# Decode attention over a paged cache: four pages in a step in place of two, both page buffers read by one step

## Chip, cores and metric

One Trainium2 chip, 8 cores, no communication between them. A time is the device time of the slowest core, in microseconds. The kernel computes one layer of a decoder trunk for a prompt of 1024 tokens and for eight sequences that each add 8 tokens to 4096 cached ones. Each core has 128 rows of the prompt and one of the eight sequences.

## What is computed

The part that the change touches is the attention of the new tokens over the cached keys and values (branch A). Cut from the reference:

```python
k_past = cache_k[l, page_table].reshape(n_dec, past_len, A_HEADS, 2, HEAD_DIM)
v_past = cache_v[l, page_table].reshape(n_dec, past_len, A_HEADS, A_V)

def diff_attn_sample(q, k, v, k_past, v_past, lam):
    s_past = jnp.einsum('bqhce,bkhce->bchqk', q, k_past).astype(jnp.float32)
    s_new = jnp.einsum('bqhce,bkhce->bchqk', q, k).astype(jnp.float32)
    s_new = jnp.where(causal, s_new, -jnp.inf)
    p = jax.nn.softmax(jnp.concatenate([s_past, s_new], axis=-1) * ATTN_SCALE, axis=-1)
    a = p[:, 0] - lam * p[:, 1]
    return (jnp.einsum('bhqk,bkhe->bqhe', a[..., :npast], v_past.astype(jnp.float32))
            + jnp.einsum('bhqk,bkhe->bqhe', a[..., npast:], v.astype(jnp.float32)))
```

8 heads times 2 components times 8 tokens are 128 rows of scores, one per partition. A page has 128 positions; its keys are 128 x 1024 floats (512 KB), its values as many. A core reads 32 pages of keys and 32 of values, 33.5 MB.

## The kernel before

The kernel is written engine by engine, with semaphores by hand. `prompt_schedule` (L210) makes one list of steps, and TensorE (PE), ScalarE (ACT) and VectorE (DVE) each walk this list in its order. `prompt` (L400) holds the walks.

The list is a projection of the whole prompt to keys and values, section by section (`k` and `v` products: L968 and L988, three matmuls per 128 rows of the contraction, since each factor is split in a high and a low part), with the attention of the core's own 128 prompt rows beside it (`score` L1015 and L1023, `turn_a` L1029, `values` L1038), and the decode attention spread in between:

- `d_score` g (L1041): scores of the queries against the keys of one step's pages, into one of the two PSUM banks `z_ps` (8 instructions of 256 columns, heads side by side in four row groups). DVE takes the maximum (L1554), ACT writes the exponentials to `d_prob` and their sum (L1304).
- `d_turn` g (L1058): transposes `d_prob` into a `t_ps` bank; DVE copies it to `d_pT` (L1569).
- `d_values` g (L1063): the transposed probabilities times the values of the same pages; ACT copies the product to `d_val` (L1317), DVE adds it to the rescaled sum (L1582).

A step has DUO = 2 pages, so there are 16 (`D_STEPS`), and a 17th (number 16) for the new tokens. `past` (L239) orders them one step apart: turn g-1, score g, values g-1. `beside` (L250) spreads them over the projection by a table of costs, `away_from_splits` (L282) holds them back while the last product of a weight chunk is under way, and lets them out after the next product. `ahead_of_scores` (L314) then lets exponentials pass a `d_score`.

Pages come by indirect DMA from POOL (L866), 512 KB each, in the order in which the steps read them (`duos`, L701). There are RING_A = 2 buffers `pages` of two pages each, and load l goes to buffer l mod 2 once the step that read this buffer before, two back in the order, is done (L862). Between them, from load SHIFT_AFTER = 10 on, POOL issues 11 copies of window state, up to 512 KB each, DRAM to DRAM (L873), one behind each load. The weights of the sections come on SP's queue, 1 MB each (L712), once the chunk that lay there is used. Two other rules of the PSUM banks matter: a product waits until the one two before it is evacuated (L910), and a turn likewise (L919).

The pages' landing is awaited at L1046 for keys and at L1067 for values:

```python
duo, s_in, count = duo_of(*step)
pe.wait_ge(s_in, count)
```

Of the kernel before, what the change touches and what calls it, by code (L numbers as in the profile page):

```python
# [23 lines left out]
P = 128  # L24
# [3 lines left out]
NT = SEQ // P  # L28
# [115 lines left out]
D_STEPS = PAGES // DUO  # L144
# [65 lines left out]
def prompt_schedule():  # L210
# [152 lines left out]
    steps += away_from_splits(beside(beside(keys(NG) + values(NG), attend(range(BH))), past(0, 5)))  # L363
    spread = (5, 9, 13, D_STEPS + 1)
# [35 lines left out]
def prompt(nc, d, sb, ps, sem, keep, s_shift, s_out, block):  # L400
# [7 lines left out]
    with ctx:  # L408
# [8 lines left out]
        with ExitStack() as early:  # L417
# [40 lines left out]
        d_prob = [sb(ctx, f"p_dprob{u}", [P, DUO * PAGE]) for u in range(2)]  # L458
        d_keep = sb(ctx, "p_dkeep", [P, 4 * P])
        d_pT, d_acc = taken(d_keep, 0, DUO, P), d_keep[:, DUO * P:4 * P]  # L460
# [26 lines left out]
                for t in (d_prob[1][:, 64:64 + (NT + 1) * ROT], d_val[:, 0:(NT + 1) * ROT])]  # L487
# [213 lines left out]
        duos = [s for s in products if s[0] in ("d_score", "d_values") and s[1] < D_STEPS]  # L701

        def duo_of(*step):

            l = duos.index(step)
            return pages[l % RING_A], s_page[l % RING_A], (l // RING_A + 1) * 16 * DUO
# [109 lines left out]
        def _(pool):  # L816
# [38 lines left out]
            for l, step in enumerate(duos):  # L855
# [5 lines left out]
                else:  # L861
                    pool.wait_ge(s_z, product(*duos[l - RING_A]))  # L862
                src = d["cache_k"] if step[0] == "d_score" else d["cache_v"]
                for j in range(DUO):
                    g = step[1] * DUO + j
# [13 lines left out]
        def _(pe):  # L879
# [25 lines left out]
            for step in order:  # L905
# [135 lines left out]
                elif kind == "d_score":  # L1041
                    if n == 0:
                        pe.wait_ge(s_new, max(copy_of("rope_q", s, 0) for s in range(NG, SECTIONS)))
                    if n < D_STEPS:
                        duo, s_in, count = duo_of(*step)
                        pe.wait_ge(s_in, count)  # L1046
                    else:
                        pe.wait_ge(s_new, copy_of("new_k", SECTIONS - 1, 0))
                    for h in A_HEAD_ORDER:
                        q = h // 2  # L1050
                        if n < D_STEPS:
                            keys, w = duo[:, :, h * P:(h + 1) * P], DUO * PAGE
                        else:
                            keys, w = keep["kTnA"][:, h, :], DEC_T
                        mm = nc.tensor.matmul(z[32 * q:32 * q + 32, 0:w], keep["qsA"][:, h, :], keys,  # L1055
                                              start=(h % 2 == 0), stop=(h % 2 == 1))
                    mm.then_inc(s_z, 1)
                elif kind == "d_turn":  # L1058
                    pe.wait_ge(s_evac, product("d_score", n, 0))
                    for b in range(DUO if n < D_STEPS else 1):  # L1060
                        mm = nc.tensor.transpose(t[:, b, :], d_prob[n % 2][:, b * PAGE:(b + 1) * PAGE], ident[:, :])
                    mm.then_inc(s_turn, 1)
                elif kind == "d_values":  # L1063
                    pe.wait_ge(s_tcd, by_dve.index(("d_turn", n, 0)) + 1)
                    if n < D_STEPS:
                        duo, s_in, count = duo_of(*step)
                        pe.wait_ge(s_in, count)  # L1067
                    else:
                        pe.wait_ge(s_evac, product("v", SECTIONS - 1, 1))
                    blocks = DUO if n < D_STEPS else 1  # L1070
                    for b in range(blocks):
                        for q in range(4):
# [1087 lines left out]
```

## Time and profile before

| | us |
|---|---|
| median of 3 runs | 616.98 |
| the 3 runs | 683.02, 597.05, 616.98 |
| the profiled execution, as a whole | 596.9 |
| its span, slowest core | 595.1 |
| spans of the 8 cores | 593.0 to 595.1 |
| PE busy in the span | 577.1 |
| DVE, ACT, POOL busy | 269.0, 196.8, 99.0 |

The decode attention begins at 110.3 us with the first `d_score` and ends near 394 us with the last `d_values`. Idle time of an engine counts only where something waits for that engine. A busy PE says little about how well PE is used, but an idle PE in front of a stage that PE bounds is lost time. The profile shows core 1.

### The profile page before, as it was taken

The numbers are of one execution on the slowest core, as the hardware profiler recorded it, in microseconds if no ns is written. First come the engines' busy times: TensorE is split into PE (matmuls) and PEld (weight loads), VectorE is DVE, ScalarE is ACT, GpSimd is POOL, SyncE is SP. The second block draws the span as 40 slices with busy tenths as digits, with TensorE's granted clock in tenths as the row PEclk, the third lists the DMA queues.
The fourth block names the chain that finished last, engine by engine and source line by source line (L and its number), as shares of the span: only waits on it lengthen the run. The fifth ranks groups of instructions, "written<-read, shape, count | busy, mean of one in ns | idle before, by whom it ended". The sixth has DMA issues, their size and how long they took to land.

```text
span 595.1 us, 11751 instructions; the slowest of 8 cores (593.0 to 595.1 us)
## 1 busy us (share of the span) xinstructions
PE 577.1 (97%) x4788; PEld 524.1 (88%) x4788; DVE 269.0 (45%) x678; ACT 196.8 (33%) x444; POOL 99.0 (17%) x124
## 2 busy tenths in 40 slices
PE   7999999999999999999999999999999999999994
PEld 7989988888888878889889888988899999999994
DVE  2694986423544345642574344744562732221002
ACT  3874344314323333242343333333344210001110
POOL 5730220121213333132222221000000000000000
PEclk8999999999999999999999999999999999999998
DMA  8997535642367868696644635169977788788970
GB/s 224 318 324 240 144 93 166 226 142 72 115 207 219 220 177 250 171 264 185 185 170 150 214 96 167 51 195 310 288 226 245 219 278 280 289 282 281 307 256 37
DMA packets 35221, 123.21 MB, mean 207 GB/s; under 512 B 6000, under 2 KB 10000, under 8 KB 32176
## 3 DMA queue, kind: packets, MB, share of 16 engines
q1 hardware_dynamic: 25344, 83.30, 43.9%
q0 software_dynamic: 9824, 39.17, 22.3%
q8 instruction: 38, 0.62, 0.4%
q14 instruction: 15, 0.12, 0.1%
HBM read 119.94 MB, written 7.96 MB: 215 GB/s over the span
## 4 chain that ended last, share of the span: by engine, by line
PE 86%; DVE 4%; DMA 4%; ACT 3%; issue 2%; SPq 1%; another core or an unknown queue 0%; ACTq 0%; DVEq 0%
PE p_z L968 17%; PE p_z L988 17%; PE m_b L1845 13%; PE m_b L1861 7%; PE p_z L1087 5%; PE p_t L1038 4%; DMA p_kT<-w_sections 4%; PE p_z L958 3%; PE p_scores L1023 3%; PE p_z L1074 2%; PE m_b L1825 2%; PE p_z L1055 2%; PE p_scores L1015 1%; PE p_t L1029 1%; PE p_z L982 1%
## 5 line engine op out<-in xcount | busy, mean ns | idle before, releaser
L988 PE MATMUL p_z<-p_whi,h_hi 128*128 128x256 f32 x328 | 95.7, 292 | 0.5 <-ACT p_val L1263 0.5
L988 PE MATMUL p_z<-p_wlo,h_hi 128*128 128x256 f32 x328 | 92.0, 280 | 0.0
L988 PE MATMUL p_z<-p_whi,h_lo 128*128 128x256 f32 x328 | 91.9, 280 | 0.0
L1845 PE MATMUL m_b<-m_h,ring 128*128 128x136 f32 x672 | 78.2, 279 | 0.0
L1845 PEld LDWEIGHTS m_b<-m_h,ring 128*128 128x128 f32 x672 | 78.0, 190 | 0.0
L968 PE MATMUL p_z<-h_hi,p_whi 128*128 128x344 f32 (+1 forms) x224 | 72.8, 325 | 0.8 <-ACT p_qT L1232 0.8
L968 PE MATMUL p_z<-h_lo,p_whi 128*128 128x344 f32 (+1 forms) x224 | 70.4, 314 | 0.0
L968 PE MATMUL p_z<-h_hi,p_wlo 128*128 128x344 f32 (+1 forms) x224 | 70.3, 314 | 0.0
L988 PEld LDWEIGHTS p_z<-p_whi,h_hi 128*128 128x128 f32 x328 | 61.7, 188 | 9.0 <-issue 4.5
L988 PEld LDWEIGHTS p_z<-p_wlo,h_hi 128*128 128x128 f32 x328 | 61.8, 188 | 0.0
L988 PEld LDWEIGHTS p_z<-p_whi,h_lo 128*128 128x128 f32 x328 | 61.8, 188 | 0.0
L866 POOL DMA_INDIRECT p_pages<-cache_k,p_rows x32 | 32.0, 1001 | 145.5 <-PE p_z L1055 129.7
L968 PEld LDWEIGHTS p_z<-h_hi,p_whi 128*128 128x128 f32 x224 | 42.1, 188 | 5.5 <-issue 3.3
L866 POOL DMA_INDIRECT p_pages<-cache_v,p_rows x32 | 31.3, 979 | 82.7 <-PE p_z L1074 42.9
L968 PEld LDWEIGHTS p_z<-h_hi,p_wlo 128*128 128x128 f32 x224 | 42.1, 188 | 0.0
L968 PEld LDWEIGHTS p_z<-h_lo,p_whi 128*128 128x128 f32 x224 | 42.1, 188 | 0.0
L1861 PE MATMUL m_b<-m_hid,ring 128*128 128x136 f32 x352 | 40.9, 279 | 0.0
L1861 PEld LDWEIGHTS m_b<-m_hid,ring 128*128 128x128 f32 x352 | 40.8, 190 | 0.0
L1263 ACT ACTIVATE p_val<-p_z,p_rstd 128x256 f32<-128x256 f32 x37 | 17.4, 471 | 49.5 <-PE p_z L988 49.5
L1509 DVE CUSTOM_DVE_ANT_0 p_prob<-p_scores,p_mask 128x1024 f32<-128x1024 f32 (+1 forms) x20 | 24.4, 1249 | 20.2 <-PE p_scores L1023 11.8
L1364 DVE TENSOR_TENSOR p_wlo<-p_raw,p_whi 128x512 fp32r<-128x512 f32 x36 | 24.5, 690 | 13.4 <-ACT p_whi L1179 11.7
L1242 ACT ACTIVATE p_kT<-p_z 128x344 f32<-128x344 f32 (+1 forms) x28 | 12.5, 445 | 54.5 <-PE p_z L968 54.5
(302 smaller groups left out, 907.1 us busy)
## 6 DMA issues: line engine op xcount, KB each, us to landing
ring<-w_own SPq DMA_DIRECT2D x90, 512.0 KB, 5.1
p_raw<-w_sections SPq DMA_DIRECT2D x13, 1024.0 KB
old_win_sample<-state_win POOLq DMA_DIRECT2D x8, 512.0 KB
p_kT<-w_sections SPq DMA_DIRECT2D x3, 1024.0 KB, 11.0
p_pages<-xT SPq DMA_DIRECT2D x4, 516.0 KB, 14.7
p_prob<-w_sections SPq DMA_DIRECT2D x2, 1024.0 KB, 6.1
p_pages<-w_sections SPq DMA_DIRECT2D x2, 1024.0 KB, 7.0
p_raw<-w_own SPq DMA_DIRECT2D x4, 512.0 KB, 4.6
```

What stands on the lines that cost most here:

```text
L866: pool.indirect_dma_start(pages[l % RING_A][:, j, :], None, src[:, :], bass.IndirectOffsetOnAxis(rows[:, g:g + 1], 0)).then_inc(s_page[l % ...
L958: mm = nc.tensor.matmul(z[:, 0:OWN], raw(l)[:, k, i * P:(i + 1) * P], xg[:, k, 0:OWN], start=(k == 0), stop=(k == KT - 1))
L968: mm = nc.tensor.matmul(z[:, 0:cols.stop - cols.start], a[:, k, half * P:(half + 1) * P], b[:, k, cols], start=(k == 0 and part_ == 0), st ...
L988: mm = nc.tensor.matmul(z[:, 0:CW], a[:, k, tok], b[:, k, :], start=(k == 0 and part_ == 0), stop=(k == KT - 1 and part_ == 2))
L1023: mm = nc.tensor.matmul(scores[:, c, b * P:(b + 4) * P], qT[half, h, 0:P], key_tiles(NG + h // 2, h % 2, half, b, 4), start=True, stop=True)
L1038: mm = nc.tensor.matmul(t[:, 0, :], aT[:, b, :], val[buf][:, at, half * P:(half + 1) * P], start=(b == 0), stop=(b == blocks_of(n) - 1))
L1087: mm = nc.tensor.matmul(z[:, 0:OWN], w[:, k * P:(k + 1) * P], h_own[:, k, 0:OWN], start=(k == 0), stop=(k == KT - 1))
L1263: nc.scalar.activation(val[buf][:, at, :], z[:, 0:CW], ACT.Copy, scale=rstd_of(tiles_of(n)[i])).then_inc(s_evac, 1)
L1364: nc.vector.tensor_tensor(w_lo[:, ks, :], raw(l)[:, ks, :], w_hi[:, ks, :].bitcast(F32), ALU.subtract).then_inc(s_wlo, 1)
L1509: nc.vector.tensor_tensor_reduce(prob[:, cols], banks[:, cols], mask[:, 0:w], 1.0, NEG, ALU.add, ALU.max, s[:, MAX + c:MAX + c + 1]).then_ ...
L1845: mm = nc.tensor.matmul(out, w[:, k * P:(k + 1) * P], h2[:, k, :], start=(k == 0), stop=(k == KT - 1))
L1861: mm = nc.tensor.matmul(out, w[:, k * P:(k + 1) * P], hid[:, f, :], start=(f == 0), stop=(f == FB - 1))
```

## The change

A step now has FOUR = 4 pages, so there are 8 steps and the one for the new tokens (number 8). One step reads both buffers, keys first and then values, so POOL can load a buffer's next pages only when the product that read the buffers is done, and that product is now the one directly before in the order. `past` puts score g, turn g and values g one behind the other. The score takes a whole PSUM bank (512 columns), and `d_prob` is one buffer of 512 columns in place of two of 256, so ACT waits for the turn before. `away_from_splits` now also keeps a distance between score, turn and values. Within a product PE waits for the first buffer ahead of its first half, and for the second ahead of its second.

```diff
-D_STEPS = PAGES // DUO
+FOUR = 2 * DUO
+D_STEPS = PAGES // FOUR
...
         for g in range(first, last):
-            if g > 0:
-                steps.append(("d_turn", g - 1, 0))
             steps.append(("d_score", g, 0))
-            if g > 0:
-                steps.append(("d_values", g - 1, 0))
+            if g < D_STEPS:
+                steps += [("d_turn", g, 0), ("d_values", g, 0)]
...
-        out, late, splitting = [], [], False
+        parting = {"d_score": ("q", "k", "v"), "d_turn": ("q", "k", "v", "score", "values", "turn_a"), "d_values": ()}
+        out, late, splitting, until = [], [], False, ()
         for step in steps:
-            decode = step[0] in ("d_score", "d_turn", "d_values")
             if step[0] in ("q", "k", "v"):
                 splitting = step in LAST_PRODUCTS
-            if decode and (splitting or late):
+            if step[0] in until:
+                until = ()
+            if step[0] in parting and (splitting or late or until):
                 late.append(step)
             else:
                 out.append(step)
-            if late and not splitting and step[0] in ("k", "v", "turn_a", "values"):
+                until = parting.get(step[0], until)
+            if late and not splitting and not until and step[0] in ("k", "v", "turn_a", "values"):
                 out.append(late.pop(0))
-                if late and out[-1][0] == "d_turn":
-                    out.append(late.pop(0))
+                until = parting[out[-1][0]]
...
-    steps += away_from_splits(beside(beside(keys(NG) + values(NG), attend(range(BH))), past(0, 5)))
-    spread = (5, 9, 13, D_STEPS + 1)
+    steps += away_from_splits(beside(beside(keys(NG) + values(NG), attend(range(BH))), past(0, 3)))
+    spread = (3, 5, 7, D_STEPS + 1)
...
-        d_prob = [sb(ctx, f"p_dprob{u}", [P, DUO * PAGE]) for u in range(2)]
+        d_prob = sb(ctx, "p_dprob", [P, FOUR * PAGE])
...
-            for l, step in enumerate(duos):
+            for l, step in enumerate([s for s in fours for _ in range(RING_A)]):
...
-                    pool.wait_ge(s_z, product(*duos[l - RING_A]))
+                    pool.wait_ge(s_z, product(*fours[l // RING_A - 1]))
...
-                    for h in A_HEAD_ORDER:
-                        q = h // 2
+                    for u in range(RING_A if n < D_STEPS else 1):
                         if n < D_STEPS:
-                            keys, w = duo[:, :, h * P:(h + 1) * P], DUO * PAGE
-                        else:
-                            keys, w = keep["kTnA"][:, h, :], DEC_T
+                            pe.wait_ge(*pages_in(u, *step))
+                        for h in A_HEAD_ORDER:
...
-                    if n >= 2:
-                        act.wait_ge(s_turn, turn("d_turn", n - 2, 0))
+                    if n > 0:
+                        act.wait_ge(s_turn, turn("d_turn", n - 1, 0))
```

What this moves is seen on two engines. POOL, the first loads of pages behind the first buffer's: before, the two buffers belong to different steps, and keys and values take turns.

```order
L866 DMA p_pages<-cache_k,p_rows 128x1024 [waits p_product,p_wlo_made]
L866 DMA p_pages<-cache_k,p_rows 128x1024
L866 DMA p_pages<-cache_v,p_rows 128x1024 [waits p_product]
L866 DMA p_pages<-cache_v,p_rows 128x1024
L866 DMA p_pages<-cache_k,p_rows 128x1024 [waits p_product]
L866 DMA p_pages<-cache_k,p_rows 128x1024
L866 DMA p_pages<-cache_v,p_rows 128x1024 [waits p_product]
L866 DMA p_pages<-cache_v,p_rows 128x1024
```

With the change two loads in a row, four pages, belong to one product.

```order
L866 DMA p_pages<-cache_k,p_rows 128x1024 [waits p_product,p_wlo_made]
L866 DMA p_pages<-cache_k,p_rows 128x1024
L866 DMA p_pages<-cache_v,p_rows 128x1024 [waits p_product]
L866 DMA p_pages<-cache_v,p_rows 128x1024
L866 DMA p_pages<-cache_v,p_rows 128x1024 [waits p_product]
L866 DMA p_pages<-cache_v,p_rows 128x1024
L866 DMA p_pages<-cache_k,p_rows 128x1024 [waits p_product]
L866 DMA p_pages<-cache_k,p_rows 128x1024
```

The second place is ACT (its walk shows the order of the products, since it evacuates each), from the evacuation of the values product 1 (`p_dval`) to the exponentials of the following score product (`p_dprob`), early in the stage, while the section's `v` products run. Before, where that score product is number 3:

```order
L1317 ACTIVATE p_dval<-p_z 128x256
L1286 ACTIVATE p_prob,p_st<-p_prob,p_st 128x1152
L1260 ACTIVATE vnA<-p_z,p_rstd 8x256
L1263 ACTIVATE p_val<-p_z,p_rstd 128x256
L1278 ACTIVATE p_aT<-p_t 128x512
L1300 ACTIVATE p_dst<-p_dmax,p_dst 128x1
L1304 ACTIVATE p_dprob,p_dst<-p_z,p_dst 128x256
```

With the change, where it is number 2:

```order
L1316 ACTIVATE p_dval<-p_z 128x256
L1277 ACTIVATE p_aT<-p_t 128x512
L1262 ACTIVATE p_val<-p_z,p_rstd 128x256
L1277 ACTIVATE p_aT<-p_t 128x512
L1277 ACTIVATE p_aT<-p_t 128x128
L1299 ACTIVATE p_dst<-p_dmax,p_dst 128x1
L1303 ACTIVATE p_dprob,p_dst<-p_z,p_dst 128x512
```

Between the two decode products lie one `v` product and one and a half prompt turns (`p_aT`). In before the score product's pages did not hang on the values product ahead of it, now they do. In the later sections five or six steps of the prompt's work lie there: in the list, values 2 is followed by two turns, `v` 3.7, values of unit 3, `k` 4.0 and score 3; values 3 and 5 by a score, a `k`, a values product and the first `v` of the section (then score 4 and 6); values 4 and 6 by values of a unit, two `v` products and a `k` (then score 5 and 7). Between values 0 and score 1 lie a values product, two `k` products and three turns. Between a score and its own values there are 12 us or more of such work in every step.

## Rows read from the trace of the kernel before

**Rows 1.** The page: busy time of each engine.
```profile
PE 577.1 (97%) x4788; PEld 524.1 (88%) x4788; DVE 269.0 (45%) x678; ACT 196.8 (33%) x444; POOL 99.0 (17%) x124
```

**Rows 2.** Decode stage: window, length; PE, PEld, DVE, ACT, POOL busy; PEclk, DMA share, GB/s.
```profile
110.30:382.60 272.30, 268.64 (x2217) 229.88 (x2217) 124.91 (x316) 95.32 (x217) 65.51 (x71) 1.00 0.58 173
```

**Rows 3.** Waits in the stage, 110.3 to 396 us.
```profile
POOL p_pages L866 <- PE p_z L1055: 165.1, 16, 23.5
...
PEld p_z L988 <- ACT p_val L1263: 4.5, 9, 0.7
...
PEld p_z L1074 <- ACT p_dprob L1304: 2.3, 3, 0.8
```

**Rows 4.** Groups by line and form, whole span.
```profile
L1055 PE MATMUL p_z<-p_pages,qsA 128*32 128x256 f32 x256 | 18.3, 385 | 0.0
...
L1304 ACT ACTIVATE p_dprob<-p_z,p_dst 128x256 f32<-128x256 f32 x16 | 7.3, 457 | 0.0
...
L1554 DVE TENSOR_REDUCE p_dst<-p_z 128x1 f32<-128x256 f32 x15 | 6.3, 423 | 37.2 <-PE p_z L1055 37.2
```

**Rows 5.** First four pages issued by POOL: start, us.
```profile
83.39 1.02 POOL L866 DMA_INDIRECT p_pages<-cache_k,p_rows  x1 [11.25 <-DVE p_rows L1458]
```

**Rows 6.** DMA queues, 83.39 to 93.80 us: queue, packets, MB, share.
```profile
q0 software_dynamic: 575, 2.10, 70.5%
```

**Rows 7.** Core 7, its first four pages, 84.1 to 95.5 us.
```profile
q0 software_dynamic: 576, 2.10, 65.2%
```

**Rows 8.** DMA queues, 127.51 to 134.10 us, two pages.
```profile
q0 software_dynamic: 287, 1.05, 51.4%
```

**Rows 9.** Chain in order of time: PE around values step 1, score step 3.
```profile
156.86 0.63 PE p_t L1029 x4
...
158.49 3.04 PE p_z L988 x24
161.53 0.55 PE p_t L1029 x5
```

**Rows 10.** The same chain, 185 to 220 us.
```profile
185.77 2.01 PE p_t L1038 x18
187.78 3.76 PE p_z L968 x24
...
212.25 1.00 PE p_z L1055 x16
213.25 1.92 PE p_scores L1023 x8
...
216.17 3.96 PE p_z L968 x24
```

**Rows 11.** The same chain, 212 to 232 us.
```profile
220.13 1.78 PE p_t L1038 x16
221.92 1.00 PE p_z L982 x16
```

**Rows 12.** POOL: page loads, with a copy of window state between.
```profile
194.99 0.97 POOL L866 DMA_INDIRECT p_pages<-cache_k,p_rows  x1 [9.24 <-PE p_z L1055]
...
197.17 0.55 POOL L873 DMA_DIRECT2D old_win_sample<-state_win  x1
...
213.56 0.96 POOL L866 DMA_INDIRECT p_pages<-cache_k,p_rows  x1 [10.88 <-PE p_z L1055]
```

**Rows 13.** DMA in that stretch, 195.0 to 209.5 us.
```profile
DMA packets 1265, 3.46 MB, mean 239 GB/s; under 512 B 324, under 2 KB 681, under 8 KB 1228
```

**Rows 14.** SP: weight loads of the sections.
```profile
187.99 0.34 SPq L712 DMA_DIRECT2D p_raw<-w_sections  x1
...
226.07 0.33 SPq L712 DMA_DIRECT2D p_raw<-w_sections  x1
```

**Rows 15.** What PE waited for near the start of the program.
```profile
PE p_scores L895 <- ACT h_hi L1200: 3.3, 2, 1.8
```

**Rows 16.** Window 9.4 to 12.8 us, columns as rows 2 (0.50: PEclk).
```profile
9.40:12.80 3.40, 3.40 (x15) 3.40 (x14) 2.41 (x3) 1.52 (x2) 2.80 (x2) 0.50 1.00 261
```

More of the change, by code:

```diff
@@ L457, in prompt @@
         comp = sb(ctx, "p_comp", [P, 2])
[L458 to L460 removed]
+        d_prob = sb(ctx, "p_dprob", [P, FOUR * PAGE])
+        d_keep = sb(ctx, "p_dkeep", [P, (FOUR + 2) * P])
+        d_pT, d_acc = taken(d_keep, 0, FOUR, P), d_keep[:, FOUR * P:(FOUR + 2) * P]
         tab_own = taken(d_keep, 0, 2, OWN)
@@ L486, in prompt @@
         rope = [t.rearrange("p (b r) -> p b r", b=NT + 1)
-                for t in (d_prob[1][:, 64:64 + (NT + 1) * ROT], d_val[:, 0:(NT + 1) * ROT])]
+                for t in (d_prob[:, 320:320 + (NT + 1) * ROT], d_val[:, 0:(NT + 1) * ROT])]
         spread = (aT[:, 0:NT, :], oA[:, :, :])
@@ L698, in sections_before, with pages_in @@
             return (0, 1) if section == NG + 1 else (section - 2,)
[L701 to L706, printed above, removed]
+        fours = [s for s in products if s[0] in ("d_score", "d_values") and s[1] < D_STEPS]
+        def pages_in(u, *step):
+            return s_page[u], (fours.index(step) + 1) * 16 * DUO
         @block.sync
@@ L1043, in _ @@
                         pe.wait_ge(s_new, max(copy_of("rope_q", s, 0) for s in range(NG, SECTIONS)))
[L1044 to L1047 removed]
+                    if n == D_STEPS:
                         pe.wait_ge(s_new, copy_of("new_k", SECTIONS - 1, 0))
[L1049 to L1050 removed]
+                    for u in range(RING_A if n < D_STEPS else 1):
                         if n < D_STEPS:
[L1052 to L1056 removed]
+                            pe.wait_ge(*pages_in(u, *step))
+                        for h in A_HEAD_ORDER:
+                            q = h // 2
+                            if n < D_STEPS:
+                                keys, w = pages[u][:, :, h * P:(h + 1) * P], DUO * PAGE
+                            else:
+                                keys, w = keep["kTnA"][:, h, :], DEC_T
+                            mm = nc.tensor.matmul(z[32 * q:32 * q + 32, u * DUO * PAGE:u * DUO * PAGE + w],
+                                                  keep["qsA"][:, h, :], keys, start=(h % 2 == 0), stop=(h % 2 == 1))
                     mm.then_inc(s_z, 1)
@@ L1059, in _ @@
                     pe.wait_ge(s_evac, product("d_score", n, 0))
-                    for b in range(DUO if n < D_STEPS else 1):
-                        mm = nc.tensor.transpose(t[:, b, :], d_prob[n % 2][:, b * PAGE:(b + 1) * PAGE], ident[:, :])
+                    for b in range(FOUR if n < D_STEPS else 1):
+                        mm = nc.tensor.transpose(t[:, b, :], d_prob[:, b * PAGE:(b + 1) * PAGE], ident[:, :])
                     mm.then_inc(s_turn, 1)
@@ L1064, in _ @@
                     pe.wait_ge(s_tcd, by_dve.index(("d_turn", n, 0)) + 1)
[L1065 to L1068, printed above, removed]
+                    if n == D_STEPS:
                         pe.wait_ge(s_evac, product("v", SECTIONS - 1, 1))
-                    blocks = DUO if n < D_STEPS else 1
+                    blocks = FOUR if n < D_STEPS else 1
                     for b in range(blocks):
+                        if n < D_STEPS and b % DUO == 0:
+                            pe.wait_ge(*pages_in(b // DUO, *step))
                         for q in range(4):
-                            v = duo[:, b, q * 256:(q + 1) * 256] if n < D_STEPS else keep["vnA"][:, :]
+                            v = pages[b // DUO][:, b % DUO, q * 256:(q + 1) * 256] if n < D_STEPS else keep["vnA"][:, :]
                             mm = nc.tensor.matmul(z[32 * q:32 * q + 32, 0:256], d_pT[:, b, 32 * q:32 * q + 32], v,
@@ L1303, in _ @@
                     if n < D_STEPS:
-                        nc.scalar.activation(d_prob[n % 2][:, :], z[:, 0:DUO * PAGE], ACT.Exp, scale=SCALE, bias=bias,
+                        nc.scalar.activation(d_prob[:, :], z[:, 0:FOUR * PAGE], ACT.Exp, scale=SCALE, bias=bias,
                                              accum_out=den).then_inc(s_evac, 1)
@@ L1309, in _ @@
                             r = slice(32 * q, 32 * q + 32)
-                            ins = nc.scalar.activation(d_prob[n % 2][r, 32 * q:32 * q + DEC_T], d_new[r, :], ACT.Exp,
+                            ins = nc.scalar.activation(d_prob[r, 32 * q:32 * q + DEC_T], d_new[r, :], ACT.Exp,
                                                        scale=SCALE, bias=bias[r, :], accum_out=den[r, :])
```

10 lines of the change are left out of this document (5 added, 5 removed).

## Prediction

> **What bounds the kernel now.** I read the page first: PE is busy for 577.1 of the 595.1 us of the span [rows 1], the other engines for less than half. Then the decode stage as one window, 110.3 to 382.6 us: PE is busy for 268.6 of 272.3 us, at a granted clock of 1.00 (2.4 GHz), while the DMA engines have a share of 0.58 [rows 2]. So PE bounds the stage, and it has 3.7 us of idle time in it. Third, who waits for whom [rows 3]: POOL waits 165.1 us for score products, with pages to issue, and PE never for a page. Each of PE's waits is on the evacuation of a product: 4.5 us in 9 places ahead of a `v` product, 2.3 us in 3 places ahead of a values product. Two conclusions. An engine other than PE that gets less work gives nothing back, unless one of these waits goes. And whatever makes PE wait for a page is added whole, as PE has no slack in which to catch up, and the cores don't wait for each other.
>
> **What the merging saves.** The arithmetic is the same: 256 records of score matmuls, 256 of values matmuls [rows 4], 32 page transposes. Eight of the 16 matmul groups on either side go as groups, not as matmuls. The 16 records of one score product take 1.00 us on the chain [rows 10], and by the union of their busy time 18.3 us / 16 = 1.14 us [rows 4], since their ends run on beneath what follows. What a border between two kinds of matmul costs has no row of its own; from these two numbers I put it between nothing and 0.2 us. With 16 borders less that is 0 to 3.2 us, and I take 2.4. Of ACT go 8 exponentials with their reading of the sum, but a 512-column one takes longer than the 457 ns of a 256-column one [rows 4]; all of it beside PE's products. Of PE's waits on evacuations (6.8 us in rows 3) some go, as there are half as many decode products to push in between, and some grow: the maximum over 512 columns is one instruction where 256 columns took 423 ns [rows 4], at most as long again, and the product two behind waits for it. Between lies a prompt product of 1.8 us or more, most often 4 us [rows 10, 11], so it is covered. I take 2.6 us off, with 0 and 5 as ends. Sum: 5 us saved, between 0 and 8. `d_prob` with one buffer costs nothing: the turn that frees it stands a whole values product ahead of the next score.
>
> **What the buffers cost.** Before, a load goes out when the product two back is done. The keys product at 212.25 us read pages issued at 194.99 [rows 10, 12], 17.3 us before. After, all four pages of a product go out when the product before it is done. From a score to its own values there is enough prompt work (12 us or more), and I take no wait there. From the values to the next score I add up the work between, by the chain.
>
> How long four pages take: the only place where before issues four in a row is the beginning. POOL starts at 83.39 us [rows 5], and by 93.80 us 2.10 MB have gone through its queue [rows 6]. So 10.4 us, for the last. Two pages take 6.6 us (127.51 to 134.10, 1.05 MB) [rows 8]. A product's end is seen by POOL 0.3 us later (212.25 + 1.00 to 213.56) [rows 10, 12]. So PE can begin with the first half 6.9 us behind the end of the product before and with the second, which it wants 1.0 us after that, at 10.7 us; there is no wait if the gap is at least 9.7 us.
>
> With window copies it is longer: load numbers 10 to 20 each have one behind them (0.5 MB) [rows 12]. With two buffers a product these are the loads of values 2 to score 5, so scores 3, 4 and 5 are hit, and one copy stands between their first two pages and the other two. From 195.0 to 209.5 us, pages, copies and small loads together ran at 239 GB/s [rows 13]. Then 2.10 + 0.52 MB take 11.0 us, plus 1.7 us to the first packet (10.4 us less 2.10 MB at 239 GB/s, or 8.8, is 1.6), 12.7 in all from the issue, 13.0 from the product's end. Where a weight load of 1 MB runs beside, its share comes on top.
>
> The gaps, product by product:
> - Score 1: values unit, two `k`, three turns: by the rows of their kinds 2.0 + 7.6 + 1.5 = 11.1 us [rows 9, 10], and 9.7 are needed. No wait.
> - Score 2: 0.63 + 3.04 + 0.55 = 4.2 us [rows 9]. Wait 9.7 - 4.2 = 5.5 us, in two pieces, 2.7 and 2.8.
> - Score 3: half a turn 0.6, `v` 3.0, values 2.0, `k` 3.8 [rows 9, 10] = 9.4 us. With the copy 13.0 - 1.0 - 9.4 = 2.6 us. The weight load that SP issues at 187.99, as `k` 4.0 begins (187.78) [rows 10, 14], falls 5.8 us behind the end of values 2, into the middle of the four pages. If three quarters of its 1.05 MB pass ahead of the last page, that is 0.79 / 0.239 = 3.3 us. Wait 5.9 us, between 2.6 and 7.
> - Score 4: score 1.9, `k` 4.0, values 1.8, small product 1.0, `v` 3.0 [rows 9 to 11] = 11.7 us against 12.0. Wait 0.3. The weights come at the end of that `v` (226.07) [rows 14], too late to disturb.
> - Score 5: values 2.0, two `v` 6.0, `k` 3.8 = 11.8 us against 12.0, and the weight load begins 2 us before the end of the gap. About a quarter of it ahead: 1.1. Wait 1.3 us, between 0.2 and 4.6.
> - Scores 6 and 7: the same gaps, no copy, 9.7 us needed. No wait, 1 us each at worst.
>
> Sum 5.5 + 5.9 + 0.3 + 1.3 = 13.0 us. Ends: 5 + 2.6 + 0 + 0.2 = 8 below, and 7 + 7 + 2 + 4.6 + 2 = 23 above, with slower loads: on core 7 the first four pages took 11.4 us (2.10 MB from 84.1 to 95.5 us) in place of 10.4 [rows 7]. The span is that of the slowest core, and beside each of four waits another core's load can be up to 1.0 us later, of which I take 0.7: 2.8 us more, which I add.
>
> **What waiting does to the clock.** PE waited near the start, 3.3 us in two pieces, the longer 1.8 [rows 15], and in the window 9.4 to 12.8 us right behind the first of them it had a granted clock of 0.50, that is 1.2 GHz [rows 16]. If each of the two long waits (5.5 and 5.9 us) is followed by 3.4 us at half speed, it costs 1.7 us each, 3.4 together; nothing at least, and 6.8 at most if the two short waits do it too. I add 3.4. The Trainium skill, "TensorE: Matmul & The Clock Gate", section "Part 1: The HAM clock gate (the "warmup" mystery)", says that an array without work falls back to 1.2 GHz and must be busy again before it gets the full clock; by that rule the same two waits would be followed by a slow stretch too, and the trace agrees with 0.50 behind the wait near the start.
>
> **The sum.** Own time of the profiled execution 596.9 (span 595.1 and 1.8 around it) - 5 + 13.0 + 2.8 + 3.4 = 611.1, rounded to 611 us: 2.4% slower. The median of the three runs shown, 616.98, lies 3.4% above the profiled execution and one of the three is at 597.05; I predict for undisturbed executions and let the upper end take in some disturbance. A measurement of this kernel can tell about 2% from no change (585 to 609 us are "within 2%").
>
> **Rivals.**
> - *Pages land in time (not slower by 2%).* The mechanism: four pages in one go pass faster than the 10.4 us at the beginning, where other loads ran too, and than 239 GB/s. For it: in the window of [rows 6] POOL's queue has a share of 70.5% only. Against: two pages alone already take 6.6 us. If a burst takes 8 us, score 2 waits 3.1 us, score 3 about 2 with its copy, the others nothing, and the clock stays: 596.9 - 5 + 5 = 597, up to 604 if the copy still costs. The point from which it decides is a burst of four pages, copy included, of about 10 us at score 3. 33%.
>  The Trainium skill, "DMA: Bandwidth & Descriptors", section "Anatomy of one DMA — SWDGE (gpsimd) path", fits a DMA from GpSimd by 2.0 us and its bytes at 436 GB/s. By that the four pages would take an estimated 6.8 us, and the kernel about 596 us; the trace has 10.4 us for them.
> - *Copies and weights collide more (slower, more than forecast).* The 11 copies, one of them inside each four pages of scores 3 to 5, and the weights cost all of their bytes, every wait drags the clock down: 596.9 - 2 + 20 + 6.8 = 622 us. For it: a copy reads and writes HBM, so its bytes count twice. Against: in [rows 13] two pages, a copy and two pages ran at the same 239 GB/s that pages alone have at the beginning (2.10 MB in 8.8 us). 15%.
> - *The change pays (faster by over 2%).* All of PE's idle time in the stage, 3.7 us, and 3.2 of borders are 7 us, 1.2%. That is no 12 us, so 2%.
> - *The forecast*, 607 to 616 us: 50%. Its lower edge lies within 2%.
>
> **How the numbers follow.** The forecast has 50%, of which a sixth falls under 609 us. Same: 0.33 + 0.08 = 0.41. Slower: 0.42 + 0.15 = 0.57. Faster 0.02. Range: the gentle end of the first rival is 597 and the hard end of the second 628; leaving out a tenth on each side gives 598 to 627.
>
> **What would show it.** Right: PE rows at `d_score` with waits for the DMA of `p_pages`, the longest at scores 2 and 3 (near 165 and 200 us), none at `d_values`; PE idle in the stage up from 3.7 to about 17 us; page loads in pairs of pairs directly behind a product's end; a granted clock under 1.00 behind scores 2 and 3. Wrong: no wait at score 2 would say that four pages need far under 10 us; waits at values products would say that 12 us of work don't cover a load; clock 1.00 throughout would take 3.4 us off; PE idle that is not in front of a decode product would say that ACT or DVE has become late.

## The result and the profile after

The change makes the kernel slower: 1.031 times the time before (95% interval 1.027 to 1.034). The profiled execution took 616.08 us, with a span of 614.3; before it was 596.9 and 595.1. Some executions of either kernel had some of their cores at a lower clock throughout, which is why the medians of six executions, 616.98 us before (596.70 to 683.02) and 624.34 after (614.36 to 640.60), lie only 1.2% apart; comparisons leave these executions out, or read the span of each core that kept its clock.

The cores one by one: before, their spans were 593.0 to 595.1 us at a mean granted clock of 0.991 to 0.996. Now each core is later by 9 to 19 us, and its clock is lower, 0.976 to 0.988.

```profile
core 0: 609.7 us, clock 0.981
core 1: 614.3 us, clock 0.977
...
core 3: 613.3 us, clock 0.976
...
core 5: 603.9 us, clock 0.985
```

The page: busy time by engine. PE is busy 2.7 us longer than in [rows 1], and its share of the span has fallen from 97% to 94%. DVE has 7.9 us less to do and ACT 5.6, and the kernel is slower all the same.

```profile
PE 579.8 (94%) x4788; PEld 527.9 (86%) x4788; DVE 261.1 (43%) x630; ACT 191.2 (31%) x412; POOL 94.9 (15%) x124
```

The waits of PE in the decode stage (total, times, longest). The first row is new: PE waited for no page before. No row has a values product (L1073) in front, and what DVE and ACT delay is small.

```profile
PE p_z L1055 <- DMA p_pages<-cache_k,p_rows: 16.3, 5, 9.6
PE p_t L1029 <- DVE p_st L1519: 1.3, 1, 1.3
PE p_t L1029 <- DVE p_prob L1528: 1.3, 3, 0.7
PE p_t L1003 <- DVE p_oB L1538: 1.0, 1, 1.0
```

Where these five waits stand, from PE's timeline (start, length, instruction, in brackets the idle time before it). Both halves of score 2 come first, then both of score 3 (the first, at 202.01, waited for nothing), the second half of score 4 and the second half of score 5. A half is 16 records; it takes 1.07 us at full clock, and 1.72 to 1.94 us behind a wait of 2.2 us or more.

```profile
166.60 1.07 PE L1055 MATMUL p_z<-p_pages,qsA 128*32 128x256 f32 x16 [1.59 <-DMA p_pages<-cache_k,p_rows]
...
170.09 1.94 PE L1055 MATMUL p_z<-p_pages,qsA 128*32 128x256 f32 x16 [2.42 <-DMA p_pages<-cache_k,p_rows]
...
202.01 1.07 PE L1055 MATMUL p_z<-p_pages,qsA 128*32 128x256 f32 x16
212.71 1.93 PE L1055 MATMUL p_z<-p_pages,qsA 128*32 128x256 f32 x16 [9.63 <-DMA p_pages<-cache_k,p_rows]
...
251.31 1.72 PE L1055 MATMUL p_z<-p_pages,qsA 128*32 128x256 f32 x16 [2.17 <-DMA p_pages<-cache_k,p_rows]
...
286.09 1.07 PE L1055 MATMUL p_z<-p_pages,qsA 128*32 128x256 f32 x16 [0.52 <-DMA p_pages<-cache_k,p_rows]
```

How the longest comes about, from the chain of waits in order of time. Values 2 ends at 192.82 us; only then does POOL issue the four pages of score 3, with a copy of window state in their midst, and the last page lands 15.2 us after its issue. On [rows 10, 12] a load went out 17.3 us before its product, and nobody waited.

```profile
190.91 1.91 PE p_z L1073 x32
192.82 0.26 issue
193.08 0.97 POOL p_pages L866
194.05 0.27 issue
194.32 0.94 POOL p_pages L866
195.26 0.55 POOL old_win_sample L873
195.82 0.27 issue
196.09 1.12 POOL p_pages L866
197.21 0.27 issue
197.48 15.19 DMA p_pages<-cache_k,p_rows
```

What the DMA engines moved meanwhile, 193 to 212 us. The burst is the time from the first issue to the last landing of a product's pages. The rate is near that of [rows 13] (226 against 239 GB/s), so the burst is long by its bytes. POOL's queue moved 3.10 MB: four pages (2.10) and both copies of the burst, of which the second is issued behind the last page. On SP's queue it was the weights (1.05 MB) and 0.13 MB of small loads. Until 212.67 us, when the last page has landed, POOL's queue comes to 3.13 MB, which is all of the pages and copies. The last 1.7 us of this move only 0.29 MB in 314 packets, 265 of them under 2 KB, from the small loads; what these cost beyond their bytes no run shows.

```profile
DMA packets 926, 4.29 MB, mean 226 GB/s; under 512 B 171, under 2 KB 209, under 8 KB 766
...
q0 software_dynamic: 633, 3.10, 60.4%
q1 hardware_dynamic: 292, 1.18, 22.1%
```

The burst of score 4, 236.7 to 251.3 us, has next to nothing of SP's queue in it, and again the bytes of both copies are through by the time its last page has landed (3.15 MB: 2.10 + 1.05).

```profile
q0 software_dynamic: 628, 3.15, 79.6%
q1 hardware_dynamic: 4, 0.03, 1.6%
```

And the clock, by windows (window, length; PE, PEld, DVE, ACT, POOL busy; PEclk, DMA share, GB/s). Three stretches had a granted clock of 0.50, that is 1.2 GHz, 17.0 us in all, and each contains the end of a wait or follows one. PE was busy for 11.10 us of them; at half speed half of this, 5.5 us, is lost. The window of the stage in [rows 2] had a clock of 1.00.

```profile
169.70:173.10 3.40, 3.01 (x21) 1.74 (x22) 0.94 (x3) 0.00 (x0) 0.77 (x1) 0.50 0.00 0
207.20:217.40 10.20, 4.69 (x24) 1.78 (x24) 1.00 (x3) 0.96 (x3) 2.18 (x3) 0.50 0.64 159
251.60:255.00 3.40, 3.40 (x25) 2.38 (x18) 1.82 (x7) 0.82 (x3) 1.42 (x2) 0.50 0.82 224
sum 17.00, PE 11.10 PEld 5.90 DVE 3.77 ACT 1.78 POOL 4.37; mean PE 3.70 PEld 1.97 DVE 1.26 ACT 0.59 POOL 1.46
```

### The profile page after: what moved, and what is told of

The parts are those of the page before. It is cut to its first block, busy times and chain, and to the rows that moved or that the text cites. A ratio compares the mean times of both kernels' runs of the same rounds, so it can differ in the third digit from the quotient of the medians.

```text
span 614.3 us, 11616 instructions; the slowest of 8 cores (603.9 to 614.3 us)
## 1 busy us (share of the span) xinstructions
PE 579.8 (94%) x4788; PEld 527.9 (86%) x4788; DVE 261.1 (43%) x630; ACT 191.2 (31%) x412; POOL 94.9 (15%) x124
## 4 chain that ended last, share of the span: by engine, by line
PE 80%; DMA 10%; DVE 2%; POOL 2%; ACT 2%; issue 2%; SPq 1%; ACTq 0%; DVEq 0%
PE p_z L988 16%; PE p_z L968 15%; PE m_b L1844 13%; PE m_b L1860 7%; DMA p_pages<-cache_k,p_rows 7%; PE p_z L1086 5%; DMA p_kT<-w_sections 3%; PE p_z L958 3%; PE p_t L1038 3%; PE p_z L1073 3%; PE p_scores L1023 2%; PE p_z L1055 2%; PE m_b L1824 2%; POOL p_pages L866 2%; PE p_t L1029 2%
## 5 line engine op out<-in xcount | busy, mean ns | idle before, releaser
L1055 PE MATMUL p_z<-p_pages,qsA 128*32 128x256 f32 x256 | 18.7, 426 | 16.3 <-DMA p_pages<-cache_k,p_rows 16.3
## 6 DMA issues: line engine op xcount, KB each, us to landing
p_pages<-xT SPq DMA_DIRECT2D x4, 516.0 KB, 14.6
```

The lines of the kernel that those rows point to most:

```text
L1055: mm = nc.tensor.matmul(z[32 * q:32 * q + 32, u * DUO * PAGE:u * DUO * PAGE + w], keep["qsA"][:, h, :], keys, start=(h % 2 == 0), stop=(h ...
```

## The experiments

Most of them are read by one more number. What comes ahead of the stage varies between cores and runs by a few us. So I count from the first score product of a core to the end of its span, and call this the rest. Before, it is 484.2 to 484.8 us on the eight cores (core 1: 595.1 - 110.3 = 484.8). After, it is 494.9 to 504.1 (core 1: 614.3 - 110.9 = 503.4).

### Only the first pages are loaded, with the change and without

Both kernels issue the loads of the first four pages alone, and every product reads these; the copies of window state stay. With the change:

```diff
             for l, step in enumerate([s for s in fours for _ in range(RING_A)]):
+                if l >= RING_A and not SHIFT_AFTER <= l < SHIFT_AFTER + len(SHIFTS):
+                    continue
...
-                for j in range(DUO):
+                for j in range(DUO if l < RING_A else 0):
...
-            return s_page[u], (fours.index(step) + 1) * 16 * DUO
+            return s_page[u], 16 * DUO
```

> The changed kernel, but only the first four pages of keys are loaded, and every score and values product reads these four; the other 60 page loads are left out, the 11 window copies stay. Theory (all of the loss is PE waiting for pages that are asked for too late, and the slower clock behind these waits): no wait of PE for p_pages, granted clock 1.00 through the stage, about 5 us less than the kernel before, 592 us, and up to 2 us more than that for new waits on DVE. Rival (merging itself costs: the 512-column chain, the turn that stands behind it, waits on DVE): 600 us or more even without loads.

The kernel before with the same left out:

```diff
             for l, step in enumerate(duos):
+                if l >= RING_A and not SHIFT_AFTER <= l < SHIFT_AFTER + len(SHIFTS):
+                    continue
...
-                for j in range(DUO):
+                for j in range(DUO if l < RING_A else 0):
...
-            return pages[l % RING_A], s_page[l % RING_A], (l // RING_A + 1) * 16 * DUO
+            return pages[l % RING_A], s_page[l % RING_A], 16 * DUO
```

> The kernel before with the same left out: only the first four pages are loaded, each product reads one of the two buffers, copies stay. It is the partner of the run with four pages once. Theory: PE never waited for a page here, so it stays within 2 us of the kernel before, 595 to 597 us, and the pair's difference is what merging alone gives, 2 to 5 us in favour of four pages. Rival: the page traffic slows something else (a split, a weight load), then this kernel gains 5 us or more too and the pair shows little difference.

With the change and no pages awaited the time is 0.994 of before (0.989 to 0.999), the profiled execution 594.52 us. Its first score starts at 111.7 us on the slowest core, its span is 592.7: a rest of 481.0, and 481.0 to 481.1 on all eight cores. A window of the stage, columns as above:

```profile
111.70:400.00 288.30, 284.07 (x2396) 248.08 (x2396) 126.89 (x301) 96.40 (x207) 5.42 (x11) 1.00 0.24 65
```

The kernel before without its later pages (598.41 us, 109 to 112 of them ahead of the first score) has a rest of 484.3 to 484.4 on all cores, the same as with them. Two things follow. The traffic of the pages costs the kernel before nothing, neither by waits nor by contention. And the merging by itself is worth 484.3 - 481.0 = 3.3 us, not 5. Everything that the change loses hangs on when pages arrive: on core 1, 503.4 - 481.0 = 22.4 us, waits and slow clock together.

### The waits filled with matmuls

To part the waits from the clock, PE does matmuls on a tile of ones, somewhat shorter than the waits were on core 1, in front of scores 2, 3 and 4.

```diff
+WARM = {(2, 0): 6, (2, 1): 8, (3, 1): 36, (4, 1): 6}
...
                     for u in range(RING_A if n < D_STEPS else 1):
+                        for _ in range(WARM.get((n, u), 0)):
+                            nc.tensor.matmul(z[:, u * DUO * PAGE:u * DUO * PAGE + P], keep["ones"][:, :], keep["ones"][:, :],
+                                             start=True, stop=True)
```

> The changed kernel with matmuls of ones into the columns that the following score matmuls write anew, put ahead of the waits for pages at score 2 (6 and 8), score 3 (36) and score 4 (6). Theory that the clock behind the waits has a price: the granted clock stays at 1.00 behind scores 2 and 3, and the time falls by 3 to 6 us against the changed kernel, to 608 to 611 us. Rival that the clock costs nothing since PE stands still for most of the slow stretch: the clock goes up and the time stays within 1 us of 614, or rises where the extra matmuls outlast the wait.

The profiled execution took 612.40 us, the lowest of four; there is no ratio. On core 1 the windows of these matmuls alone (columns PE, PEld, POOL busy, PEclk, DMA share, GB/s) give 13.46 us, and 1.7 us of page waits are left.

```profile
165.00:167.20 2.20, 1.50 (x12) 1.42 (x12) 0.00 (x0) 1.00 0.84 220
167.20:172.00 4.80, 2.05 (x16) 1.86 (x16) 0.00 (x0) 1.00 0.55 201
200.00:214.00 14.00, 8.30 (x72) 8.11 (x72) 0.00 (x0) 1.00 0.85 217
244.00:248.00 4.00, 1.60 (x12) 1.41 (x12) 0.00 (x0) 1.00 0.76 184
sum 25.00, PE 13.46 PEld 12.81 POOL 0.00; mean PE 3.37 PEld 3.20 POOL 0.00
```

The clock is 1.00 throughout the stage on core 1. The rest of core 1 is 607.8 - 111.3 = 496.5, less by 6.9 than after the change; fill and waits together are 15.2 in place of 16.3, so 1.1 of the 6.9 are that, and the other 5.8 us go with the clock. That is near the 5.5 worked out above from PE's busy time at 0.50. Without fill and waits the rest is 481.3 to 482.7 us on the eight cores. With the change, the rest without its page waits is 485.0 to 488.9: 485.0 to 485.4 on the cores with 10.2 us of slow clock in the stage, 486.4 on the one with 13.7, 487.1 to 487.3 on those with 17.1, and 488.9 on the one with 23.9. As a change to the kernel the fill is worth little, since the fixed fill costs as much as the wait, and more on cores that would have waited less: core 5 has 610.5 us in place of 603.9.

### The kernel before, with loads one product ahead

The theory that the distance is the cause, not the number of pages: in the kernel before, each load of two pages waits for the product directly before.

```diff
-                    pool.wait_ge(s_z, product(*duos[l - RING_A]))
+                    pool.wait_ge(s_z, product(*duos[l - 1]))
```

> The kernel before, two pages in a step as they were, but each load waits for the product directly before it in the order, not for the one two back. Theory (a wait is the time of the burst, 6.9 us for two pages, less the gap between the two products): the gaps of 2 to 4 us between a score and the values product behind it give waits of 3 to 5 us in about ten places, 35 to 45 us in all, most in front of values products, plus some for the clock: 630 to 650 us. Rival (the size of the burst is what hurts, and two pages are small enough to be hidden): below 610 us.

The profiled execution took 675.26 us, the others 688 and 692. The direction is as expected; the size is not, it lies well above my range. The waits of the slowest core (span 673.5):

```profile
PE p_z L1074 <- DMA p_pages<-cache_v,p_rows: 53.2, 13, 5.8
PE p_z L1055 <- DMA p_pages<-cache_k,p_rows: 2.4, 1, 2.4
```

and a window of its stage, with a clock of 0.91:

```profile
110.00:470.00 360.00, 303.03 (x2319) 257.12 (x2318) 130.15 (x333) 99.16 (x229) 67.62 (x71) 0.91 0.40 133
```

The order of before puts a values product close behind a score, and with this edit their two pages are only asked for when the score is done: 13 waits of 4.1 us. 673.5 is 78.4 us over the 595.1 of before; 55.6 are page waits, and I take most of the other 22.8 for the clock, by the 0.91, but no run measures it apart. The run shows that the lost distance alone is enough for page waits, with bursts of two pages. It also shows by contrast what the new order of the changed kernel does well: score and values stand 12 us and more apart there, and no values product waits.

### One neighbour of the pages taken away at a time

Three edits of the changed kernel, each meant for one term of the sum. First, the copies of window state are issued behind the pages of a values product, so that none stands in a score's burst.

```diff
-                if SHIFT_AFTER <= l < SHIFT_AFTER + len(SHIFTS):
+                for shift in (SHIFTS[2 * (step[1] - 1):2 * step[1]] if step[0] == "d_values" and step[1] > 0 and l % RING_A else ()):
```

> The changed kernel with the 11 window copies issued two at a time behind the second buffer's pages of the values products 1 to 6, so that no copy stands among the four pages of a score. Theory (copy bytes inside the burst at 239 GB/s): 2 to 3 us less wait at score 3 and the 2 us at score 4 gone: 4 to 6 us less than the changed kernel, 609 us. Rival (copies are only the visible traffic, the weight load alone makes the long wait): score 3 keeps 9 us, and the time stays within 2 us of 614.

Ratio 1.017 (1.015 to 1.020), spans 599.1 to 606.4 us, on the mean of the cores 5.8 us less than after the change. The waits of core 6 in the stage:

```profile
PE p_z L1055 <- DMA p_pages<-cache_k,p_rows: 8.4, 3, 3.7
```

Over the cores the longest wait is 2.4 to 4.3 us, where it was 5.7 to 9.6, and the time at 1.2 GHz falls to 6.8 to 13.7 us. At score 3 the wait is shorter by 2.2 to 8.6 us, 4.8 on the mean of the cores, where my sum had 2.3 for its one copy (12.0 - 9.7).

Second, the weight loads of four chunks wait until a score product has its pages.

```diff
+AFTER_SCORE = {17: 3, 18: 4, 19: 5, 20: 6}
...
                 wait_until_free(l)
+                if l in AFTER_SCORE:
+                    sp.wait_ge(s_z, product("d_score", AFTER_SCORE[l], 0))
```

> The changed kernel with the weight loads of K5, V5, K6 and V6 held on SP's queue until the scores 3, 4, 5 and 6 are done. Theory (the weights take a share of the burst): the wait at score 3 falls from 9.6 to about 5 us, its slow clock stretch gets shorter, 4 to 6 us less than the changed kernel, 609 us; the weights themselves are not late. Rival (the copy inside the burst makes the wait): score 3 keeps over 8 us, time within 2 us of 614.

The median is 625.9 us, with no ratio. In the profiled execution cores 0, 1, 4 and 5 had a mean clock of 0.938, and core 3 came to its first score 7 us late (117.5 us). The other three, 2, 6 and 7, have spans of 602.2, 603.7 and 598.9, against 607.3, 608.4 and 604.2 after the change: 5.0 us less on the mean. At score 3 they wait 1.3, 3.8 and 1.9 us in place of 6.8, 8.1 and 5.9: 4.6 less on the mean, where my sum had 3.3 for the weights. Core 2:

```profile
PE p_z L1058 <- DMA p_pages<-cache_k,p_rows: 5.8, 3, 2.9
```

Third, score 2 is moved behind a later values product of the prompt, so that its gap is wider.

```diff
+    steps = scaled_in_time(ahead_of_scores(in_two(steps)))
+    steps.remove(("d_score", 2, 0))
+    steps.insert(steps.index(("values", 2, 0)) + 1, ("d_score", 2, 0))
+    return steps
```

> The changed kernel with score 2 moved in the list from ahead of v 3.3 to behind values 2 of the prompt, so that 11.6 us in place of 4.2 lie between values 1 and it. Theory: the wait of 4 us at score 2 is gone with its slow clock stretch (1.7 us), nothing new at values 2 (about 10.6 us of work for a need of 9.7): 5 us less than the changed kernel, 609 to 610 us. Rival (the delay only moves): the wait turns up at values 2 or at score 3, and the time stays within 2 us.

The median is 624.0 us, with no ratio. Cores 0 to 5, with clocks of 0.986 to 0.992, have spans of 598.8 to 606.6 us, less than after the change by 2.5 to 15.2 and by 7.3 on the mean. The wait at score 2 is gone, score 3 still has 5.3 to 8.5 us, and values 2 has come too close to its score. Core 3:

```profile
PE p_z L1058 <- DMA p_pages<-cache_k,p_rows: 9.1, 2, 8.5
...
PE p_z L1076 <- DMA p_pages<-cache_v,p_rows: 1.0, 1, 1.0
```

### All three together

The edits of the last three kernels in one:

```diff
+AFTER_SCORE = {17: 3, 18: 4, 19: 5, 20: 6}
...
+    steps.insert(steps.index(("values", 2, 0)) + 1, ("d_score", 2, 0))
...
+                    sp.wait_ge(s_z, product("d_score", AFTER_SCORE[l], 0))
...
+                for shift in (SHIFTS[2 * (step[1] - 1):2 * step[1]] if step[0] == "d_values" and step[1] > 0 and l % RING_A else ()):
```

> Copies behind values loads, weights behind scores and score 2 later, all three together. Theory: no wait for pages of more than 1 us is left anywhere and the clock stays at 1.00 from 20 us on; the time comes to that of the changed kernel less 16 us of waits and 4 to 5 us of clock, 594 to 598 us, so no slower than the kernel before. Rival (bandwidth in total is the bound, a wait that is taken from one place turns up in the next): 602 us or more, with waits for pages or for weights at other places.

Ratio 1.001 (0.999 to 1.003), median 597.4 us: the whole loss is gone. Spans are 591.0 to 594.2, on the mean 16.2 us under the changed kernel; the three edits alone sum to 18.1 (means over eight, three and six cores), so their shares overlap little. On the slowest core:

```profile
PE p_z L1061 <- DMA p_pages<-cache_k,p_rows: 1.0, 1, 1.0
```

and a window of the stage of the same core with the clock back at 1.00:

```profile
110.00:400.00 290.00, 283.18 (x2380) 246.36 (x2381) 125.03 (x298) 94.64 (x204) 63.68 (x71) 1.00 0.55 171
```

The same bytes move in the stage as before (171 GB/s here, 173 in [rows 2]). So it is not the DMA rate on the whole that bounds the changed kernel, but what shares a burst that has too little time. The rest is 482.3 to 484.7 us here: of the 3.3 us that merging gains, page waits of 1.0 to 2.0 us and other small losses take back 2.3 on the mean of the cores.

### The first buffer given back half a product earlier

POOL's load into buffer 0 waits for the first half of a product only, through a semaphore of its own.

```diff
+        s_half = sem("p_first_half_read")
...
-                    pool.wait_ge(s_z, product(*fours[l // RING_A - 1]))
+                    if l % RING_A == 0:
+                        pool.wait_ge(s_half, l // RING_A)
+                    else:
+                        pool.wait_ge(s_z, product(*fours[l // RING_A - 1]))
...
+                        if n < D_STEPS and u == 0:
+                            mm.then_inc(s_half, 1)
...
+                        if n < D_STEPS and b == DUO - 1:
+                            mm.then_inc(s_half, 1)
```

> The changed kernel, where a buffer is asked for again as soon as the half of the product that reads it is done, for the first buffer about 1 us earlier than now (a semaphore behind the first half of each decode product). Theory (each wait is burst less gap): 1 us less at each of the three waits, at scores 2, 3 and 4, and a little of the slow clock: 3 to 4 us less than the changed kernel, 610 to 611 us. Rival (the second buffer's pages, asked for as late as now, end the burst whatever the first does): under 1 us.

Ratio 1.023 (1.018 to 1.027) where the change has 1.031: about 5 us better, and by the two intervals uncertain by some 3. About 1 us at each of four waits and some of the clock behind them would make that, but its profile has page waits from 3.8 to 14.6 us on the cores and doesn't show the split. Half a product ahead is not enough.

### Everything, with two more small waits aimed at

The three edits and the halves, and two steps swapped to remove the new waits of PE on DVE.

```diff
+    for step, ahead in (("combine", 2, 0), ("d_values", 1, 0)), (("scale", 2, 0), ("d_turn", 2, 0)):
+        steps.remove(step)
+        steps.insert(steps.index(ahead), step)
```

> Copies behind values loads, weights behind scores and score 2 later, and with them the early release of the first buffer and two steps moved in the list: combine 2 ahead of the addition of values 1, and scale 2 ahead of turn 2, where PE waited 1.3 and 1.0 us for DVE. Theory: the last wait for pages, 1 us at score 3, and 2 us of waits for DVE go: 3 us less than with the three together, 594 us, ratio to the kernel before 0.993 to 0.997. Rival (merging is paid for by waits that only change place): ratio 1.000 or more.

Ratio 0.999 (0.996 to 1.001): a miss, this is no faster than before. Spans are 591.9 to 594.0. Of the two small waits one is gone (`p_oB`) and one is not. Core 5:

```profile
PE p_t L1042 <- DVE p_prob L1545: 3.3, 4, 1.1
PE p_t L1042 <- DVE p_st L1536: 1.5, 1, 1.5
PE p_z L1068 <- DMA p_pages<-cache_k,p_rows: 1.1, 1, 1.1
```

and on core 2 a values product now waits for its pages:

```profile
PE p_z L1088 <- DMA p_pages<-cache_v,p_rows: 3.2, 1, 3.2
```

No version that loads all its pages beats the kernel before by more than its measurement is uncertain. With only two buffers and four pages in a step, each wait that was closed opened a smaller one, and the prize was 3.3 us at most.

## Why the prediction was right or wrong

- **What bounds it: right.** PE had no slack: its waits for pages and the slow clock came on top in full. Loads left out change neither the rest of before nor its clock.
- **Where PE would wait: right.** The waits are at scores 2, 3, 4 and 5, the longest at 3 (9.63 us), none at a values product, none at score 1.
- **The size of the waits: nearly right in the sum, wrong in two terms.** Forecast were 13.0 us and 2.8 for the slowest core, 15.8 together; core 1 had 16.3, and the eight cores 9.6 to 16.3. Errors of both signs stand behind this. Score 2 waited 4.0 us, not 5.5, for the gap was 5.3 us and not 4.2 (166.60 - 1.59 - 159.72): the new wait of 1.3 us for DVE (`p_st`) stands in it. The burst was nearly as forecast (170.09 - 159.72 = 10.4, 10.7 expected). Score 3 waited 9.6, not 5.9, and score 4 2.2, not 0.3. Score 5 had 0.5, not 1.3.
- **The step of the waits that failed, at scores 3 and 4,** is "one copy stands between their first two pages and the other two". I gave the copy behind the fourth page no price, since it is issued last. But its bytes were through before the last page landed: 3.15 MB at score 4 is four pages and two copies. A second copy of 0.5 MB at 239 GB/s is 2.2 us, near the error at score 4, 2.2 - 0.3 = 1.9. At score 3 the same 0.48 MB, the last quarter of the weights (0.26) and 0.13 MB of small loads turn the 3.41 MB that I had counted into 4.29. These 0.88 MB are 3.7 us at 239 GB/s, and the error is 9.6 - 5.9 = 3.7. Taken away alone, the copies were worth 4.8 us of this wait and the weights 4.6, on the mean of the cores read; the share of the small loads no run shows.
- **The clock: right in its mechanism, and of the four terms of the sum the one mis-sized most.** Forecast were 3.4 us from two stretches of 3.4 us; on core 1 it was 17.0 us in three stretches, at a price of 5.8 us by the filled waits and 5.5 by PE's busy time. I had let a stretch begin where the wait ends, and had left score 4 out. The long one also covers 5.5 us of the wait itself, which costs nothing more, and it goes on to 217.4 us, 4.7 us behind the wait.
- **What the merging saves: overstated,** 5 us against 3.3 us. The 2.6 us for waits on evacuations rested on a misreading: the 4.5 and 2.3 us of [rows 3] are rows of PEld, the loading of weights, which runs beside PE's matmuls. PE's own waits in the stage of before were 3.5 us:

```profile
PE p_t L1003 <- DVE p_dkeep L1569: 1.0, 3, 0.3
PE p_t L1029 <- DVE p_prob L1529: 1.0, 2, 0.6
PE p_z L988 <- ACT p_val L1263: 0.5, 3, 0.2
PE p_t L1029 <- issue: 0.5, 1, 0.5
PE p_t L1029 <- ACT p_aT L1278: 0.5, 2, 0.3
```

  After the change they are 4.2 us without the pages, so they grew by 0.7 in place of falling by 2.6. That leaves the borders between kinds of matmul (2.4 taken, up to 3.2 allowed) as the likely source of the gain; no run parts it.
- **The sum.** On core 1: 0.6 us later at the first score, 3.8 saved behind it (484.8 - 481.0), 16.3 of waits, and what remains, 6.1, for the clock: 19.2 us, that is 595.1 to 614.3. Forecast were 14.2. The missing 5 us are the clock (2.7), the merging (1.2), the late first score (0.6) and the waits (0.5).
- **The level: the step of the sum that failed as a stated time** is its base, "Own time of the profiled execution 596.9", put up against a median of 616.98. The 14.2 us were added to 596.9, and the result, 611, lies 1% under the median of the three runs shown. So the number says a gain of 1% where the sum behind it says a loss of 2.4%. The runs showed a loss on either base: 596.9 became 616.08 from profiled execution to profiled execution (3.2%), and the medians of six went from 616.98 to 624.34. A forecast has to be stated on the base against which it will be read.
- **The rivals.** That pages land in time fell at score 3, where the burst took 19.6 us (193.08 to 212.67 us) and not 10. By the Trainium skill, "DMA: Bandwidth & Descriptors", section "Anatomy of one DMA — SWDGE (gpsimd) path", four pages are an estimated 6.8 us; four in a row without a neighbour took 10.1 us on the chain at score 2 (159.98 to 170.05), so the trace doesn't agree for a burst. That copies and weights collide more was true in its mechanism and not in its size: the profiled execution, 616.08 us, stayed under 622.

## What to carry to other kernels

Before two loads are joined into one step, ask how far ahead of their product they can now be issued, and put the work in between beside the time of the whole burst. Here one step came to read both buffers, and the lead of a second product was lost. The Trainium skill, "Trainium Kernel Development and Optimization", section "Best Practices", says to double-buffer so that DMA and compute overlap. The runs agree, and show that two buffers alone don't give the overlap: with both in use, loads asked for only one product ahead cost 78 us by the slowest core's span in the kernel before, and the change 19.

Price a burst by all that moves until its last packet has landed, on every queue, also what is issued behind it. And add to each wait of PE in a dense stretch the slow clock around its end, by the PE work that falls into it.

Ask first what the change could win at best: with the arrival of pages taken out of the question it was 3.3 us of 597.

## What was unexpected of the hardware

- The order of issue on POOL's queue did not protect a load: a 0.5 MB copy from DRAM to DRAM, issued behind all four pages of a burst and 5.5 us after the first of them (198.57 against 193.08), had moved all its bytes by the time the last page landed: the queue had passed 3.13 MB by then (212.67 us) and 3.15 MB in the next burst (251.3 us). The landing of the copy itself is recorded later, 15.8 us after its issue. The Trainium skill, "DMA: Bandwidth & Descriptors", section "Two DMAs through the same engine are not ordered", says that nothing orders DMAs across the 16 engines, and the trace agrees as far as it goes: bytes issued later did not wait for those issued earlier.
- Four page loads (2.10 MB) without a neighbour took 10.1 us from the first issue at score 2, and at score 6 all of their bytes were through within 8.4 us (307.8 to 316.2). With two copies and a weight load beside them it was 19.6 us at score 3.
- A wait of 9.6 us cost 10.2 us at 1.2 GHz, one of 2.2 us still 3.4 us, while the 0.5 us at score 5 cost none. At score 3 the slow stretch began within the wait (at 207.2 us, 5.5 before its end) and outlasted it by 4.7 us; at score 4 it began 0.3 us behind the end.
- In the kernel before, with loads one product ahead, 55.6 us of short waits went with a mean clock of 0.947 on the slowest core, and with some 20 us of span beyond the waits themselves.
